# Depthwise convolution: the last six taps of channel blocks 4 and 5 computed on TensorE, and four weight blocks of the modulation moved behind the sums of squares

### What does this kernel compute?

```python
def adaln(cond, w, b):
    m = jax.nn.silu(cond) @ w + b
    return jnp.split(m[:, None, :], N_MOD, axis=-1)

def layer_norm(x, g, b):
    x32 = x.astype(F32)
    mu = jnp.mean(x32, axis=-1, keepdims=True)
    xc = x32 - mu
    y = xc * lax.rsqrt(jnp.mean(xc * xc, axis=-1, keepdims=True) + EPS)
    return (y * g.astype(F32) + b.astype(F32)).astype(x.dtype)

def conv_module(h, pw1, dw, dw_b, ln_g, ln_b, pw2):
    a, g = jnp.split(h @ pw1, 2, axis=-1)
    u = a * jax.nn.sigmoid(g)
    u = lax.conv_general_dilated(u, dw[:, None, :], window_strides=(1,), padding=[(CONV_PAD, CONV_PAD)],
                                 dimension_numbers=('NWC', 'WIO', 'NWC'), feature_group_count=D_MODEL) + dw_b
    u = jax.nn.silu(layer_norm(u, ln_g, ln_b))
    return u @ pw2
```

### What does the change do?

The taps 25 to 30 of blocks 4 and 5 become twelve more diagonal products on TensorE, behind the 62 of blocks 6 and 7, in the PSUM banks 3 and 5; VectorE adds each bank to its block with one addition in the place of six taps. Between the sums of the mean TensorE now does the first four `GATE1` blocks only; the other four stand behind the sums of squares. The bias of that product (`add_bias(4)`), its transpose and `modulation(4)` move to later places.

```diff
+    SHARED = 2
+    PE_TAPS = 6
+    DVE_TAPS = DVE_BLOCKS * CW - SHARED * (PE_TAPS - 1)
+    DIAG_OF = [(DVE_BLOCKS + i, w) for i in range(PE_BLOCKS) for w in range(CW)]
+    DIAG_OF += [(DVE_BLOCKS - SHARED + i, CW - PE_TAPS + w) for i in range(SHARED) for w in range(PE_TAPS)]
...
-                j, w = DVE_BLOCKS + n // CW, n % CW
+                j, w = DIAG_OF[n]
...
-                for n in range(max(DIAGS, CW * i), CW * (i + 1)):
+                for n in range(max(DIAGS, CW * i), CW * (i + 1) if i < PE_BLOCKS - 1 else len(DIAG_OF)):
                     diagonal(n)
...
-                    if w == 0:
+                    shared = j - (DVE_BLOCKS - SHARED)
+                    if shared >= 0 and w == CW - PE_TAPS:
+                        dve.wait_ge(sem("diag_used"), PE_BLOCKS * CW + PE_TAPS * (shared + 1))
+                        dve.wait_ge(taps, m - 1)
+                        dve.tensor_tensor(v[:, j, :], v[:, j, :], ps[:, 3 + 2 * shared, 0:CV], ALU.add).then_inc(taps, 1)
+                    elif w == 0:
...
-            add_taps(done + POST_TAPS[1], DVE_BLOCKS * CW)
+            add_taps(done + POST_TAPS[1], DVE_TAPS)
...
             for q in range(2):
                 make_lo(dve, pw2_chunk(q))
-            add_bias(4)
             dve.wait_ge(sem("ln_root"), 1)
...
             make_lo(dve, pw2_chunk(2))
+            add_bias(4)
+            make_lo(dve, pw2_chunk(3))
             modulation(4)
-            make_lo(dve, pw2_chunk(3))
...
-            for m in range(PE_BLOCKS * CW):
-                i, w = m // CW, m % CW
+            for m in range(len(DIAG_OF)):
+                j, w = DIAG_OF[m]
+                own = j >= DVE_BLOCKS
+                w0 = 0 if own else CW - PE_TAPS
+                b = j - DVE_BLOCKS if own else 3 + 2 * (j - DVE_BLOCKS + SHARED)
                 pe.wait_ge(sem("diag_made"), m + 1)
-                pe.matmul(ps[:, i, 0:CV], diag[:, m % DIAGS, :], u[:, DVE_BLOCKS + i, w:w + CV],
-                          start=w == 0, stop=w == CW - 1).then_inc(sem("diag_used"), 1)
+                last = pe.matmul(ps[:, b, 0:CV], diag[:, m % DIAGS, :], u[:, j, w:w + CV], start=w == w0, stop=w == CW - 1)
+                last.then_inc(sem("diag_used"), 1)
...
-                    pe.wait_ge(sem("dve_taps"), (j // 2 + 1) * 2 * CW - 1 + j % 2)
+                    pe.wait_ge(sem("dve_taps"), min((j // 2 + 1) * 2 * CW, DVE_TAPS) - 1 + j % 2)
                 last = pe.matmul(ps[:, 4, 0:CV], ones[:, :], v[:, j, :], start=n == 0, stop=n == DK - 1)
                 if j == DVE_BLOCKS - 3:
-                    for k in range(DK):
+                    for k in range(4):
                         ada(GATE1 + k, 1, DK + k)
             last.then_inc(sem("ln_mean"), 1)
             for j in range(DK):
                 pe.wait_ge(sem("ln_square"), j + 1)
                 pe.matmul(ps[:, 5, 0:CV], ones[:, :], sq[:, j % 2, :], start=j == 0, stop=j == DK - 1)\
                     .then_inc(sem("ln_summed"), 1)
+            for k in range(4, DK):
+                ada(GATE1 + k, 1, DK + k)
...
-                if q == 0:
+                if q == 1:
                     turn_rows(4)
```

More of the change, by code:

```diff
@@ L910, in _ @@
             modulation(3)
-            add_taps(done + POST_TAPS[1], DVE_BLOCKS * CW)
+            add_taps(done + POST_TAPS[1], DVE_TAPS)
             dve.wait_ge(sem("ln_mean"), 1)
-            dve.wait_ge(sem("dve_taps"), DVE_BLOCKS * CW)
+            dve.wait_ge(sem("dve_taps"), DVE_TAPS)
             dve.wait_ge(sem("conv_evac"), PE_BLOCKS)
```

### Where does the old version spend its time?

The page is one execution under the profiler, slowest core; times in us unless marked ns, Lnnn a source line. Parts: engine busy times, 40 slices in busy tenths (PEclk is TensorE's granted clock), DMA queues, the critical chain, the costliest instruction groups (busy, mean ns, idle before and its releaser), DMA issues.

```text
span 1571.1 us, 19887 instructions
## 1 busy us (share of the span) xinstructions
PE 1453.8 (93%) x7153; PEld 1172.1 (75%) x7153; DVE 1096.3 (70%) x1423; ACT 769.8 (49%) x795; POOL 38.1 (2%) x61
## 2 busy tenths in 40 slices
PE   4999879999999977999999679999999999999996
PEld 1884446999999866778877457787877877877874
DVE  2686975334343467788888648788787787887786
ACT  2420254213222245465655247676676676665662
POOL 1000000000000011000000100000000000000000
PEclk7999989999999987999999879999999999999998
DMA  9888266443433322222223108797897887987971
GB/s 354 306 315 329 107 210 243 167 134 107 133 114 107 106 71 89 85 70 64 83 88 100 55 27 298 274 363 274 280 341 279 304 327 275 349 289 271 350 289 73
DMA packets 136277, 318.02 MB, mean 202 GB/s; under 512 B 5951, under 2 KB 42119, under 8 KB 130087
## 3 DMA queue, kind: packets, MB, share of 16 engines
q1 hardware_dynamic: 132992, 310.14, 55.8%
q0 software_dynamic: 2384, 5.54, 1.1%
q10 hardware_dynamic: 855, 1.74, 0.3%
HBM read 315.63 MB, written 1.77 MB: 202 GB/s over the span
## 4 chain that ended last, share of the span: by engine, by line
PE 80%; DVE 10%; ACT 5%; issue 3%; DVEq 0%; ACTq 0%
PE ps L263 22%; PE ps L265 22%; PE ps L264 22%; DVE v L872 3%; PE ps L1721 3%; PE ps L1606 2%; DVE wl L247 2%; ACT wh L241 2%; PE ps L1332 1%; PE ps L1637 1%; PE ps L1378 1%; PE ps L1610 1%; DVE x L349 1%; DVE yacc L1260 1%; DVE xn L348 1%
## 5 line engine op out<-in xcount | busy, mean ns | idle before, releaser
L247 DVE TENSOR_TENSOR wl<-raw,wh 128x2048 fp32r<-128x2048 f32 x253 | 575.3, 2288 | 150.0 <-ACT wh L241 149.6
L241 ACT ACTIVATE wh<-raw 128x2048 fp32r<-128x2048 f32 x253 | 483.8, 1916 | 292.9 <-PE ps L265 246.7
L263 PE MATMUL ps<-wh,xgh 128*128 128x512 f32 x480 | 193.6, 403 | 10.1 <-DVE yacc L1260 5.1
L265 PE MATMUL ps<-wh,xgl 128*128 128x512 f32 x480 | 190.3, 396 | 0.0
L264 PE MATMUL ps<-wl,xgh 128*128 128x512 f32 x480 | 190.2, 396 | 0.0
L263 PE MATMUL ps<-hTh,wh 128*128 128x384 f32 x480 | 164.6, 343 | 0.0
L264 PE MATMUL ps<-hTl,wh 128*128 128x384 f32 x480 | 163.1, 340 | 0.0
L265 PE MATMUL ps<-hTh,wl 128*128 128x384 f32 x480 | 163.0, 340 | 0.0
L263 PEld LDWEIGHTS ps<-wh,xgh 128*128 128x128 f32 x480 | 90.4, 188 | 35.9 <-issue 8.1
L265 PEld LDWEIGHTS ps<-wh,xgl 128*128 128x128 f32 x480 | 90.4, 188 | 22.0
L264 PEld LDWEIGHTS ps<-wl,xgh 128*128 128x128 f32 x480 | 90.5, 189 | 20.3
(11 more groups left out here) (287 smaller groups left out, 2312.7 us busy)
## 6 DMA issues: line engine op xcount, KB each, us to landing
raw<-in_moe_w SPq DMA_DIRECT2D x180, 1024.0 KB, 6.0
raw<-in_ada_w SPq DMA_DIRECT2D x48, 1024.0 KB, 6.8
raw<-in_ffn_w SPq DMA_DIRECT2D x33, 1024.0 KB, 5.6
raw<-in_conv_pw SPq DMA_DIRECT2D x12, 1024.0 KB, 12.1
raw<-in_mla_wo SPq DMA_DIRECT2D x8, 1024.0 KB, 4.8
raw<-in_mla_wuq SPq DMA_DIRECT2D x8, 768.0 KB, 4.7
gate<-gates_dram POOLq DMA_DIRECT2D x8, 512.0 KB, 4.9
raw<-in_mla_wukv SPq DMA_DIRECT2D x8, 512.0 KB, 3.7
```

The lines of the kernel that those rows point to most:

```text
L241: act.activation(wh[:, split_no(s) % HL, :], raw[:, s % RAW, :], ACT.Copy).then_inc(hi_made, 1)
L247: eng.tensor_tensor(wl[:, split_no(s) % HL, :], raw[:, s % RAW, :], wh[:, split_no(s) % HL, :], ALU.subtract).then_inc(lo_made, 1)
L263: nc.tensor.matmul(out_, sh, mh, start=start, stop=False)
L265: return nc.tensor.matmul(out_, sl, mh, start=False, stop=stop)
```

### What were the times without the change?

| what | value |
|---|---|
| profiled execution, its own time | 1572.87 us |
| span in its profile | 1571.1 us |
| PE (TensorE) busy | 1453.8 us (93%) |
| DVE (VectorE) busy | 1096.3 us (70%) |
| ACT (ScalarE) busy | 769.8 us (49%) |
| granted TensorE clock, mean | 0.961 of full |
| chain that ended last, by engine | PE 80%, DVE 10%, ACT 5% |
| line of the taps, L872, in that chain | 3% of the span |

### Did it help?

The kernel needs nearly the same time, 0.23% more.

The change makes the kernel slower: 1574.76 us median (1572.72 to 1577.25, 14 runs) beside 1571.13 us before (1569.11 to 1573.72, 14 runs). That is 3.6 us, or 0.23%; the ratio is 1.0023, with a 95% interval of 1.0015 to 1.0031.

What follows compares the result with a forecast made beforehand. VectorE's taps were taken to bind the stretch before the change; afterwards late pw2 loads delay ScalarE's squares. Terms 5.1 + 1.2 - 1.0 = +5.3 us gave 1574.8 us, 8 times in 10 between 1571.0 and 1577.5.

Steps and rivals of the forecast that it cites:

- VectorE's gain: Layer norm stretch: twelve taps fall away and two additions come in, so VectorE is done some 5 us earlier.
- The shift of the GATE1 blocks: On TensorE, twelve more diagonal products at 0.68 us each put off everything behind them by 8.1 us.
- the rounding of the pw2 blocks moves by the same 8.1 us: On ScalarE ahead of the first square: rounding ends at 209.0 us, not 200.92; squares start about 5.1 us later.
- ScalarE's slack of 3.1 us: Between rounding the second pw2 block and the first square: 3.1 us of slack, said to be used up.
- The slow sums of squares: On TensorE after some 11 us idle: the first sums of squares, 6.49 us in all, lose an estimated 1.2 us.
- The 1.0 us given back: Behind the sums of squares: moved blocks fill an idle stretch before pw2, add_bias leaves VectorE's path; 1.0 us back together.
- The way to the faster side: pw2 blocks land some 7 us sooner, ScalarE is ready in time: about 1563.5 us; faster by over 0.2% given 0.12.

### Why was the prediction right?

The forecast was 1574.8 us and 5.3 us slower; measured were 1574.76 us and 3.6 us slower. The direction and the cause were right, and the size was too high by 1.7 us. That the time itself was met is luck: the 5.3 us were added to 1569.56 us, the median of three runs before, and fourteen runs before gave 1571.13, 1.6 us more.

- The main cause: twelve more diagonal products on TensorE put off the modulation blocks (GATE1) behind them by 7.8 us; the loads of the pw2 weights wait until these have been read, since the six weight buffers are filled in strict order; and ScalarE must round two pw2 blocks before its first square of the layer norm. The forecast said so, and the runs show it. The first square came 3.0 us later than before although VectorE was ready 6.7 us sooner. With the four GATE1 blocks done ahead of the twelve products, and all twelve kept, the kernel took 1561.4 us, 10.6 us less than before. With the loads left late and only the rounding put behind the squares it took 1568.0.
- The products alone, with all modulation blocks where they were, took 1576.75 us beside 1572.02 before; the move of the four blocks alone took 1571.33, no difference. So the loss belongs to the products: 4.7 us by themselves (2.7 to 6.0 by the interval) and 3.6 with the move (2.4 to 4.9). The move did not cause it, and whether it gave a little of it back is inside the noise.
- VectorE's gain, called about 5 us, was there: in the changed kernel its taps and additions were done 28.3 us behind the start of blocks 4 and 5, and 33.9 before, 5.6 us less. The last two sums of the mean, started on a TensorE that had hardly idled, took 1.61 us and not 3.03, and the first centring came 6.7 us sooner.
- The shift of the GATE1 blocks, called 8.1 us, was 7.8.
- The step that was mis-sized most is the one behind it, that the rounding of the pw2 blocks moves by the same 8.1 us and the squares come 5.1 us late: the second pw2 block was rounded only 6.1 us later, and the squares started 3.0 us later. Less ScalarE's slack of 3.1 us, as the forecast had it, that gives the 3.0. From the start of the first GATE1 block to the start of that rounding 15.3 us passed in both traces of before, and 13.6 to 13.7 in both of after. Why the loads took less was not isolated. It is not that fewer loads stand behind them: with the products alone, where as many stand there as before, it was 13.7 too, and with the move alone, where fewer do, 15.6.
- The slow sums of squares, called 1.2 us, cost 2.45 us in one execution and 1.4 in another. They go with the idle TensorE: with ScalarE's rounding behind the squares they took 6.49 us as before. What sets how long the half rate lasts was not isolated.
- The 1.0 us given back, by a start of pw2's first products at the full rate, came in one execution of the changed kernel (1.4 us from the reciprocal to VectorE's first sum of the residual behind pw2) and not in the other, where those products began at the full rate and then fell to 0.43 us each, as before. Added up, that sum came 2.75 us later than before in the one and 5.42 in the other; the 3.6 us of the medians lie between. The Trainium skill, page "TensorE: Matmul & The Clock Gate", section "What's actually happening", says that the engine's clock is halved after idleness and that the point where it changes varies from run to run; the traces agree, with 8.94 and 7.90 us for the same sums in two executions of the changed kernel.
- The way to the faster side, which needed the pw2 blocks some 7 us sooner and was put at 1563.5 us, is what the kernel with early GATE1 blocks does: counted from the start of blocks 4 and 5, the second was rounded 11.1 us sooner than with the change, and it took 1561.4.

### What carries over to other kernels?

Before work is put on an engine because it is ready early, list what its later instructions release: here a buffer, by it a load, and by that an engine that stands in another's way. A transfer in a strict order of buffers ties unrelated products to each other, so the reader that frees a buffer belongs ahead of added work, not behind it. When an engine in program order waits for a load that the next step does not need, put that work behind the step.

### What did the runs show of the hardware?

- TensorE's rate behind an idle stretch moves a stage by 1 to 2 us from one execution to the next: the sums of squares took 8.94 and 7.90 us in two traces of the changed kernel, and the opening of layer 2 took 63.4 and 60.3 us in two of the kernel before. Of these 3.1 us, 1.5 lie in one stage: in both traces TensorE idles 2.85 us there, and its products then run at the half rate for 6.1 us in one and 2.7 in the other. The rest of the 3.1 us was not assigned. The stage in the first and in the second trace (columns as in the stages above; the clock is 0.66 and 0.83):

```profile
593.00:603.00 10.00, 7.15 (x23) 5.58 (x22) 7.02 (x19) 4.59 (x9) 4.08 (x6) 0.66 0.77 241
592.00:602.00 10.00, 7.15 (x30) 5.63 (x29) 8.69 (x20) 4.62 (x9) 4.08 (x6) 0.83 0.77 240
```

- A difference of 4 us in 1571 cannot be read off two single traces; the medians carry it.
- How long the half rate lasts is not told by the idle stretch right ahead alone: it differed behind equal ones, as above, and the sums of squares took 8.94 us behind 10.90 us of idleness with the whole change and behind 3.44 us with the products alone. Before, two sums of the mean took 3.03 us at the half rate after an idle of 4.47 us, and the sums of squares behind them ran at the full rate, 6.49 us. With the move of the four GATE1 blocks alone, after an idle of 12.99 us, the same two sums took 3.03 us again, and the sums of squares still lost 2.1 us, 8.62 in all.
